# Attention values: one stationary tile for both halves, two products per half sequence, row halves added by VectorE

### What does this kernel compute?

```python
s = jnp.where(mask, s + bias, NEG_INF)          # scores of a head, 256 x 256
p = softmax(s)
o = jnp.einsum('bhqk,bhkd->bhqd', p, v)         # values: 256 keys, 64 columns per head
y = concat(o of all heads) * silu(gates)
x = layer_norm(alpha * x + y @ w_out)
```

### Which lines change?

The hi and lo halves of a head's values now lie side by side in one stationary tile of 128 columns (`vs`), one tile for each half of the keys. TensorE multiplies this tile by the lo half and by the hi half of the probabilities, so that rows 0 to 63 of the bank hold what vhi gives and rows 64 to 127 what vlo gives. ScalarE copies one row half of each head into `YT`, crossing rows as the layout needs; VectorE adds the other row half and releases the bank. The product of the two lo halves, which was not computed before, is now part of the sum. ScalarE, which writes first into the tile of the last group, now does the wait that VectorE did there.

```diff
-        vhi = [at(f"vhi{g}", "W", 4 * KB * (g % 2), [128, 2, 512], f32r) for g in range(4)]
-        vlo = [at(f"vlo{g}", "A", (16, 20, 16, 24)[g] * KB, [128, 2, 512], f32r) for g in range(4)]
+        vs = [[at(f"vs{g}0", "W", 4 * KB * (g % 2), [128, 8, 128], f32r),
+               at(f"vs{g}1", "A", (16, 20, 16, 24)[g] * KB, [128, 8, 128], f32r)] for g in range(4)]
 # scalar, v2
+                    if j == 3:
+                        e.wait_ge(*full("scores", 23))
                     for t in range(2):
-                        e.activation(vhi[j][:, t, :], acc[u % 2][t][:, :], ACT.Copy,
+                        e.activation(vs[j][t][:, :, 0:64], acc[u % 2][t][:, :].rearrange("p (h d) -> p h d", h=8), ACT.Copy,
                                      scale=rstd[2][:, t:t + 1]).then_inc(s_vh, 1)
 # scalar, att
-                            e.activation(YT[0:64, p, :], side[n % 4][0:64, 0:256], ACT.Copy)
-                            e.activation(YT[64:128, p, :], side[n % 4][0:64, 256:512], ACT.Copy).then_inc(s_read[n % 4], 1)
+                            e.activation(YT[0:64, p, :], side[n % 4][64:128, 0:256], ACT.Copy).then_inc(s_yv, 1)
+                            e.activation(YT[64:128, p, :], side[n % 4][0:64, 256:512], ACT.Copy).then_inc(s_yv, 1)
 # vector, v2
-                    if j == 3:
-                        e.wait_ge(*full("scores", 23))
                     for t in range(2):
                         e.wait_ge(s_vh, 2 * j + t + 1)
-                        e.scalar_tensor_tensor(out=vlo[j][:, t, :], in0=acc[u % 2][t][:, :], scalar=rstd[2][:, t:t + 1],
-                                               in1=asf(vhi[j][:, t, :]), op0=ALU.mult, op1=ALU.subtract).then_inc(ev, 1)
+                        e.scalar_tensor_tensor(out=vs[j][t][:, :, 64:128],
+                                               in0=acc[u % 2][t][:, :].rearrange("p (h d) -> p h d", h=8),
+                                               scalar=rstd[2][:, t:t + 1], in1=asf(vs[j][t][:, :, 0:64]), op0=ALU.mult,
+                                               op1=ALU.subtract).then_inc(ev, 1)
 # vector, att
+            def add_halves(p):
+                n = SN["values", p]
+                e.wait_ge(s_yv, 2 * p + 2)
+                for i in range(2):
+                    rows = slice(64 * i, 64 * i + 64)
+                    c = e.tensor_tensor(YT[rows, p, :], side[n % 4][rows, 256 * i:256 * i + 256], YT[rows, p, :], ALU.add)
+                c.then_inc(s_read[n % 4], 1)
+                        if a % 2 and a >= 3:
+                            add_halves((a - 3) // 2)
 # tensor, values(p)
-                        for n, (x, y) in enumerate(((vlo[g], PT), (vhi[g], PTl[g]), (vhi[g], PT))):
-                            f = e.matmul(bank[0:64, 256 * i:256 * i + 256],
-                                         x[:, s, 128 * j + 64 * i:128 * j + 64 * i + 64],
-                                         y[i][:, s, :], start=s == 0 and n == 0, stop=s == 1 and n == 2)
+                        for n, y in enumerate((PTl[g], PT)):
+                            f = e.matmul(bank[:, 256 * i:256 * i + 256], vs[g][s][:, 2 * j + i, :], y[i][:, s, :],
+                                         start=s == 0 and n == 0, stop=s == 1 and n == 1)
```

More of the change, by code:

```diff
@@ L344, in two_block_program @@
         s_pn, s_ph, s_pl = sem("s_pn"), sem("s_ph"), sem("s_pl")
-        s_vh, s_yh, s_yl = sem("s_vh"), sem("s_yh"), sem("s_yl")
+        s_vh, s_yv, s_yh, s_yl = sem("s_vh"), sem("s_yv"), sem("s_yh"), sem("s_yl")
         s_var, s_sd, s_rs, s_nmu = sem("s_var"), sem("s_sd"), sem("s_rs"), sem("s_nmu")
```

### What did one profiled run look like?

One profiled execution on the slowest core, in us unless ns is written; L12 is line 12 of the kernel. 1 busy time (PEld: TensorE's weight loads), 2 busy tenths in 40 slices (PEclk: granted clock), 3 DMA queues, 4 the chain that ended last, 5 costly groups with the idle time before them and its releaser, 6 DMA issues.

```text
span 2235.5 us, 24482 instructions
## 1 busy us (share of the span) xinstructions
PE 2224.4 (100%) x10378; PEld 1851.4 (83%) x10378; DVE 1265.5 (57%) x1029; ACT 991.2 (44%) x950; POOL 222.8 (10%) x253
## 2 busy tenths in 40 slices
PE   9999999999999999999999999999999999999998
PEld 8888888888888888888888888888888888888886
DVE  6587645546555545555544544454555577676655
ACT  7465654333333443444433333333444455555542
POOL 1023010000000000000000100000100122253201
PEclk9999999999999999999999999999999999999999
DMA  9554456678787766655555555555556765656663
GB/s 322 182 182 161 165 182 199 211 222 221 235 237 229 213 207 204 223 180 185 186 195 192 181 197 194 185 191 189 188 188 205 237 193 174 191 168 181 210 237 118
DMA packets 217101, 444.91 MB, mean 199 GB/s; under 512 B 9316, under 2 KB 10484, under 8 KB 216096
## 3 DMA queue, kind: packets, MB, share of 16 engines
q1 hardware_dynamic: 206976, 411.07, 55.8%
q0 software_dynamic: 9728, 32.18, 6.1%
q10 hardware_dynamic: 288, 0.10, 0.0%
HBM read 427.08 MB, written 12.06 MB: 196 GB/s over the span
## 4 chain that ended last, share of the span: by engine, by line
PE 100%; DVE 0%; POOL 0%; POOLq 0%; ACT 0%; issue 0%
PE acc L1354 31%; PE acc L1355 31%; PE acc L1356 31%; PE side L1364 2%; PE side L1442 1%; PE side L1378 1%; PE side L1414 1%; PE side L1428 1%; PE acc L1369 0%; PE side L1399 0%; PE side L1397 0%; PE side L1398 0%; PE side L1464 0%; PE side L1465 0%; POOL X L651 0%; PE side L1486 0%
## 5 line engine op out<-in xcount | busy, mean ns | idle before, releaser
L941 DVE TENSOR_TENSOR wlo<-raw,whi 128x2048 fp32r<-128x2048 f32 x380 | 892.0, 2348 | 746.9 <-ACT whi L668 746.9
L668 ACT ACTIVATE whi<-raw 128x2048 fp32r<-128x2048 f32 x380 | 727.6, 1915 | 781.6 <-PE acc L1356 760.3
L1354 PE MATMUL acc<-whi,setA_lo 128*128 128x512 f32 x1792 | 700.6, 391 | 0.0
L1356 PE MATMUL acc<-whi,setA_hi 128*128 128x512 f32 x1792 | 697.4, 389 | 0.0
L1355 PE MATMUL acc<-wlo,setA_hi 128*128 128x512 f32 x1792 | 697.4, 389 | 0.0
L1354 PE MATMUL acc<-whi,setB_lo 128*128 128x512 f32 x1280 | 502.9, 393 | 0.0
L1355 PE MATMUL acc<-wlo,setB_hi 128*128 128x512 f32 x1280 | 498.8, 390 | 0.0
L1356 PE MATMUL acc<-whi,setB_hi 128*128 128x512 f32 x1280 | 498.3, 389 | 0.0
L1356 PEld LDWEIGHTS acc<-whi,setA_hi 128*128 128x128 f32 x1792 | 336.4, 188 | 70.3
L1354 PEld LDWEIGHTS acc<-whi,setA_lo 128*128 128x128 f32 x1792 | 336.7, 188 | 68.8 <-DVE wlo L941 0.3
L1355 PEld LDWEIGHTS acc<-wlo,setA_hi 128*128 128x128 f32 x1792 | 336.7, 188 | 68.4
(11 more groups left out here) (206 smaller groups left out, 1014.5 us busy)
## 6 DMA issues: line engine op xcount, KB each, us to landing
raw<-in_w_in SPq DMA_DIRECT2D x188, 1024.0 KB, 5.2
raw<-in_w_ffn_up SPq DMA_DIRECT2D x64, 1024.0 KB, 5.1
raw<-in_w_ffn_down SPq DMA_DIRECT2D x64, 1024.0 KB, 5.1
raw<-in_w_gla_out SPq DMA_DIRECT2D x16, 1024.0 KB, 5.1
raw<-in_w_conv_out SPq DMA_DIRECT2D x16, 1024.0 KB, 5.2
raw<-in_w_o SPq DMA_DIRECT2D x16, 1024.0 KB, 5.1
raw<-in_w_out SPq DMA_DIRECT2D x16, 1024.0 KB, 5.2
t_scratch<-t5v POOLq DMA_DIRECT2D x8, 512.0 KB, 7.2
```

Source lines behind the costliest of these rows:

```text
L668: e.activation(whi[r][:, :, :], raw[r][:, :, :], ACT.Copy).then_inc(s_hi, 1)
L941: e.tensor_tensor(wlo[r][:, :, :], raw[r][:, :, :], asf(whi[r][:, :, :]), ALU.subtract).then_inc(s_lo, 1)
L1354: e.matmul(o, xl, whi[r][:, k, :], start=kk == 0, stop=False)
L1356: f = e.matmul(o, xh, whi[r][:, k, :], start=False, stop=kk == 15)
```

### What were the times without the change?

| | before |
|---|---|
| time, median of 3 runs | 2237.36 us (2237.14 to 2237.76) |
| profiled execution: its own time / its span | 2237.34 us / 2235.5 us |
| TensorE (PE) busy | 2224.4 us, 100% |
| VectorE (DVE) busy | 1265.5 us, 57% |
| ScalarE (ACT) busy | 991.2 us, 44% |
| GpSimd (POOL) busy | 222.8 us, 10% |
| chain that ended last | PE 100% |
| granted TensorE clock | 0.998 |

### Did it help?

The kernel needs nearly the same time, 0.16% less.

The changed kernel takes 2233.87 us (median of 20 runs, 2232.59 to 2236.71), against 2237.54 us before (20 runs, 2237.05 to 2237.77): ratio 0.9984, 95% interval 0.9978 to 0.9991. That is 3.7 us less, about half of the 7.3 us forecast and outside the forecast range of 2228.0 to 2232.8. The runs also spread over 4.1 us where those of before spread over 0.7.

The account below looks back on a forecast made before the run. The prediction took TensorE to bound the kernel everywhere: 2237.4 us less 7.3 us for 64 removed matmuls, with VectorE's 11 us of additions absorbed in its idle time, gave 2230.1 us, range 2228.0 to 2232.8.

Parts of the forecast that it names:

- TensorE bounds the kernel, so removed matmuls come off the end one for one: Whole kernel: TensorE is busy for the whole span, so time removed from its stream shortens the run equally, barring new waits.
- Four matmuls fewer a pair at 114 ns, with the eight that are left at the same pitch, 7.3 us in all: Values jobs of 16 head pairs: 64 fewer matmuls, wider weight load hidden, job about 0.91 us, 7.3 us saved.
- Each addition takes half of one of 512 columns, 0.35 us: VectorE, two 64x256 additions per pair: about 0.35 us each from 685 ns for 128x512, 11 us in all.
- VectorE's idle time takes the additions up, and there is no new wait on TensorE: Attention steps: 0.74 us of VectorE idle nearly absorbs 0.7 us per pair; bank released 1.7 us later, before scores need it.
- The rival named as strongest: VectorE's in-order queue: each pair's 0.7 us of additions reaches TensorE, 11.2 us, ending at 2241.3 us; no separate chance given.

### Why was the prediction half right?

The main cause: the shorter products are worth 6.6 us on TensorE, as a run of the changed kernel without the additions and without the last six heads' bias loads shows (2230.90 us against 2237.47); with both in place TensorE runs into a chain of the other engines, waits 2.2 us for a PSUM bank at the last pair's scores and 0.3 us for a later weight split (VectorE's making of the lo half of a weight piece), and the kernel ends at 2233.87 us.

- **TensorE bounds the kernel, so removed matmuls come off the end one for one.** Right up to the values of the fourteenth pair: TensorE's lead over the kernel before grew by 0.415 us a pair. Between those values and the next pair's 2.45 us were lost at once, and 0.55 us more ahead of the sixteenth pair's.
- **Four matmuls fewer a pair at 114 ns, with the eight that are left at the same pitch, 7.3 us in all.** The term was too big by 0.7 us. The pitch (the distance from one start to the next) with a stationary tile of 128 columns is 119 ns. The 114 ns for this width were read from the gate's matmuls as 0.8/7 from starts that the view rounds to 0.1 us; the chain of waits has the same eight matmuls as 0.96 us, or 120 ns each, in the kernel before. That the wider weight load stays hidden was right: its records grew from 134 to about 190 ns, the pitch by 5 ns. The page "TensorE: Matmul & The Clock Gate" of the Trainium skill, section LDWEIGHTS, lets a load's time grow with its columns (P/1.2 ns), which makes 53 ns for 64 more columns, an estimate; the trace agrees with 56. The loads themselves, 134 and 190 ns, last longer than the 53 and 107 ns that the same formula gives (estimates).
- **Each addition takes half of one of 512 columns, 0.35 us.** They take 0.418 us: 256 columns took 418 ns where 512 took 685, so half the columns is not half the time.
- **VectorE's idle time takes the additions up, and there is no new wait on TensorE.** This is the step that failed: TensorE waited 2.2 us for a bank that VectorE freed late. It was argued from one step of the program, the first with values, and of one bank, and there it holds: TensorE did not wait. But VectorE's room differs from step to step. In the step in which TensorE first transposes gates for the output, VectorE must free two more banks before the next scores, and in the kernel before it did so 0.56 us before they were wanted. The additions lie directly ahead of that work and put 0.88 us on it.
- **What was left out: a chain that does not speed up with TensorE.** In the last group of heads (24 to 31) GpSimd fetches a head's bias, adds the mask, and fetches the next; VectorE can't read a head's scores without it. From the group's first scores to those of its fourth head that takes 17.1 us before and 17.3 after, while TensorE comes to the critical step 1.25 us sooner (three pairs' values at 0.415). This gain alone is more than the 0.56 us of slack. Leaving out the bias loads of the last six heads, with all additions kept, brought the changed kernel from 2233.87 to 2231.35 us; the same edit in the kernel before brought nothing (2237.38 against 2237.47). Leaving out the additions alone brought it to 2232.01 us, with 0.8 us of the wait still there. Neither is the cause alone: their gains of 2.5 and 1.9 us add up to more than the 3.0 us that both together bring.
- **The rival named as strongest** put every pair's additions on TensorE's path, 11.2 us. The path was the right one, VectorE's queue and a late bank, but it bites at one pair of sixteen, and with the late biases only.

Not wholly settled is how the 1.9 us that come back without the additions divide. The profiled executions of the two kernels lie 1.4 us apart: 0.88 us are the additions on the chain, and 0.47 us the scores of head 27, which VectorE reads that much sooner ahead of the gate transposes (16.93 against 16.46 us). Whether the additions or the scatter of the loads moved the latter is not shown.

### What carries over to other kernels?

When the bounding engine gets shorter, look for the chains of the other engines that don't get shorter with it, and read the smallest slack at which they hand over over the whole stretch, not at the first repetition: here 0.56 us at one handover out of sixteen was what the change had to spend, against 1.25 us of gain and 0.88 us of added work. VectorE was idle for 28% of the attention steps before the change (busy 211 of 294 us), yet work moved to it was free only in the steps where its queue had nothing due right behind. The pitch of a short group of matmuls is best read from a view that gives the group's length, not from starts rounded to a tenth of a microsecond.

### What did the runs show of the hardware?

VectorE and GpSimd slow each other. A VectorE split of two SBUF operands takes 2.29 us alone and 2.95 us beside GpSimd's mask addition in the changed kernel; without these mask additions the same splits took 2.29. Beside the issuing of bias loads alone, with no mask addition, a split of the changed kernel took 2.28 us (at 1994.09). The "GPSIMD Engine Reference" of the Trainium skill, section 1 (Specifications), says that GpSimd's SBUF interfaces are shared with VectorE and that VectorE operations with two SBUF inputs contend with it; the traces agree.

In these traces the one that starts later is the one that takes longer. The split that started 0.49 us behind a mask addition (2071.89 against 2071.40) took 2.95 us, and the addition 1.28. The split that started 0.74 us ahead of one (2041.16 against 2041.90) took 2.29 us, and the addition 2.71. Of the time lost here this is a small part: the two splits ahead of the late bank took 2.91 and 2.73 us in the kernel before, against 3.02 and 2.95.

The scatter of the runs is a hint and no more: 0.7 us before and 4.1 us after (20 runs each), and 0.4 us in seven runs of the changed kernel without the last bias loads. A DMA that lands at varying times on the chain would do that. But seven runs without the loads and the additions spread over 1.4 us, and eleven of the kernel before without the loads over 1.6, so the source of the scatter is not shown.
